# Expert rows of a PEER layer gathered as two transfers per tile, u halves ahead of v halves

**Profile.** The page is one execution under the profiler, slowest core; times in us unless marked ns, Lnnn a source line. Parts: engine busy times, 40 slices in busy tenths (PEclk is TensorE's granted clock), DMA queues, the critical chain, the costliest instruction groups (busy, mean ns, idle before and its releaser), DMA issues.

```text
span 497.4 us, 4042 instructions; the slowest of 8 cores (490.6 to 497.4 us)
## 1 busy us (share of the span) xinstructions
PE 370.1 (74%) x1256; PEld 194.4 (39%) x1256; DVE 346.6 (70%) x638; ACT 146.6 (29%) x256; POOL 179.3 (36%) x123
## 2 busy tenths in 40 slices
PE   0027599998987999866958767996599778877662
PEld 0025488787855556534636311331123112221110
DVE  2529656899877599989665769755874588474455
ACT  1023055437256266566351311210021101300010
POOL 2026028231227166148390422333233424232400
PEclk9999869998589799898586968999899979888998
DMA  7981899996759268779899799999999999999970
GB/s 205 302 268 53 228 295 323 316 342 200 211 185 301 86 221 262 253 238 294 280 321 333 227 311 339 336 335 337 341 322 344 339 329 318 346 324 326 335 280 21
DMA packets 24685, 137.05 MB, mean 276 GB/s; under 512 B 4564, under 2 KB 4692, under 8 KB 11224
## 3 DMA queue, kind: packets, MB, share of 16 engines
q1 hardware_dynamic: 13432, 69.49, 43.7%
q0 software_dynamic: 9216, 67.11, 40.2%
q10 hardware_dynamic: 2016, 0.19, 0.3%
HBM read 136.52 MB, written 0.26 MB: 275 GB/s over the span
## 4 chain that ended last, share of the span: by engine, by line
PE 37%; DMA 27%; DVE 24%; issue 8%; ACT 2%; ACTq 1%; POOL 1%; DVEq 0%
DMA expert_rows<-in_uv,expert_index 20%; PE banks L1500 10%; DVE cond_sums L666 5%; DMA token_mask<-in_valid 5%; PE banks L1151 4%; PE banks L1152 4%; PE banks L1153 4%; DVE weights_lo L797 3%; PE banks L1397 2%; PE banks L1294 1%; PE banks L1456 1%; DMA cond_raw<-in_w_cond 1%; PE banks L1139 1%; ACTq L397 1%; PE banks L1228 1%
## 5 line engine op out<-in xcount | busy, mean ns | idle before, releaser
L1500 PE MATMUL banks<-expert_rows,act_of_token 128*64 128x512 f32 x256 | 133.2, 657 | 46.6 <-DVE act_of_token L1081 46.4
L357 POOL TENSOR_TENSOR weights_lo<-weights_raw,weights_hi 128x1024 fp32r<-128x1024 f32 x36 | 96.3, 2688 | 105.0 <-ACT weights_hi L382 103.6
L367 POOL DMA_INDIRECT expert_rows<-in_uv,expert_index x64 | 69.4, 1084 | 144.0 <-PE banks L1500 126.1
L1092 DVE CUSTOM_DVE_ANT_0 expert_rows<-expert_rows,u_twice 128x1024 f32<-128x1024 f32 x64 | 78.3, 1224 | 61.2 <-DMA expert_rows<-in_uv,expert_index 61.0
L1500 PEld LDWEIGHTS banks<-expert_rows,act_of_token 128*64 128x64 f32 x256 | 34.0, 147 | 140.2 <-DVE act_of_token L1081 84.2
L666 DVE SCALAR_TENSOR_TENSOR cond_sums<-cond_raw,c_act,cond_sums 128x1024 f32<-128x1024 f32 x42 | 65.1, 1550 | 11.3 <-DMA cond_raw<-in_w_cond 10.8
L382 ACT ACTIVATE weights_hi<-weights_raw 128x1024 fp32r<-128x1024 f32 x58 | 59.3, 1051 | 22.4 <-PE banks L1397 12.2
L1151 PE MATMUL banks<-u_hi,weights_hi 128*128 128x512 f32 (+1 forms) x96 | 39.5, 412 | 12.3 <-DVE u_lo L693 12.3
L624 ACT ACTIVATE act<-h 128x1 f32<-128x1 f32 x64 | 12.3, 200 | 122.1 <-DVE h L1092 122.0
L797 DVE TENSOR_TENSOR weights_lo<-weights_raw,weights_hi 128x1024 fp32r<-128x1024 f32 x22 | 38.2, 1743 | 7.2 <-ACT weights_hi L382 6.9
L1152 PE MATMUL banks<-u_lo,weights_hi 128*128 128x512 f32 (+1 forms) x96 | 38.7, 403 | 0.0
(11 more groups left out here) (242 smaller groups left out, 482.8 us busy)
## 6 DMA issues: line engine op xcount, KB each, us to landing
weights_raw<-in_w_all SPq DMA_DIRECT2D x34, 1024.0 KB, 9.9
cond_raw<-in_w_cond SPq DMA_DIRECT2D x48, 512.0 KB, 8.4
xT<-in_w_all SPq DMA_DIRECT2D x3, 1024.0 KB, 8.3
xT<-in_xT SPq DMA_DIRECT2D x2, 1024.0 KB, 11.4
keys<-in_keysT SPq DMA_DIRECT2D x1, 1024.0 KB, 11.1
last_query_weights<-in_w_all SPq DMA_DIRECT2D x1, 1024.0 KB, 9.8
expert_rows<-in_uv,expert_index POOLq DMA_INDIRECT x64, 10.9
gate_rows<-in_b_cond SPq DMA_DIRECT2D x1, 512.0 KB, 18.6
```

The lines of the kernel that those rows point to most:

```text
L357: pool.tensor_tensor(wlo[:, q % PARTS, :], piece_raw(q), whi[:, q % PARTS, :].bitcast(F32), ALU.subtract).then_inc(s["lo_pool"], 1)
L367: pool.indirect_dma_start(uv[:, i % SLOTS, :], None, a["uv"], bass.IndirectOffsetOnAxis(ap=eidx[:, j, k:k + 1], axis=0))\
L1092: dve.tensor_tensor_reduce(u, u, xd[:, :], 1.0, 0.0, ALU.mult, ALU.add, hcol[:, i:i + 1])\
L1500: ins = pe.matmul(bank[2 + h][0:TOK, :], diag[:, i % 2, :], uv[:, i % SLOTS, D + h * 512:D + (h + 1) * 512], start=(i == 0), stop=(i == TI ...
```

**Old kernel.**

| | before |
|---|---|
| time, median of 3 runs | 503.28 us (502.08 to 507.1) |
| profiled execution: its own time | 499.15 us |
| span of its slowest core | 497.4 us |
| spans of the 8 cores | 490.6 to 497.4 us |
| PE busy | 370.1 us (74%) |
| DVE busy | 346.6 us (70%) |
| POOL busy | 179.3 us (36%) |
| DMA queue q0 (the gathers) | 9216 packets, 67.11 MB |
| DMA queue q1 (most other loads) | 13432 packets, 69.49 MB |

**Reference program.**

```python
def peer_ffn(u, w_query, sub_keys1, sub_keys2, expert_u, expert_v):
    ...
    e_idx = (jnp.take_along_axis(i1, top_ij // PEER_TOPK, axis=-1) * PEER_NKEYS
             + jnp.take_along_axis(i2, top_ij % PEER_TOPK, axis=-1))
    gate = jax.nn.softmax(top_s, axis=-1).astype(u.dtype)
    ...
    def block(args):
        xt, et, gt = args
        h = jnp.einsum('td,thkd->thk', xt, expert_u[et])
        act = jax.nn.gelu(h, approximate=False) * gt
        return jnp.einsum('thk,thkd->td', act, expert_v[et])
```

**Modification.** Each tile is fetched by two indirect transfers, 4 KB of each row at a time, into two arrays with six slots each and with semaphores of their own. The v half of a tile is issued behind the u half of the tile two further on. A u slot is taken again once the dot product of its tile is done, a v slot once its matmuls are. TensorE now waits for the v half itself. The rows in device memory keep their layout.

```diff
+V_BEHIND = 2
...
-                [("expert_rows", [P, SLOTS, 2 * D], F32)])
+                [("expert_u_rows", [P, SLOTS, D], F32), ("expert_v_rows", [P, SLOTS, D], F32)])
...
-        gathered = [sem(f"gathered{i}") for i in range(SLOTS)]
+        u_gathered = [sem(f"u_gathered{i}") for i in range(SLOTS)]
+        v_gathered = [sem(f"v_gathered{i}") for i in range(SLOTS)]
...
-                for i in range(TILES):
+                def expert_rows(rows, i, first, done):
                     j, k = i // TOPK, i % TOPK
-                    if k % 8 == 0:
-                        pool.wait_ge(s["eidx"], 2 * j + k // 8 + 1)
-                    if i >= SLOTS:
-                        pool.wait_ge(s["tile_mm"], i - SLOTS + 1)
-                    pool.indirect_dma_start(uv[:, i % SLOTS, :], None, a["uv"],
-                                            bass.IndirectOffsetOnAxis(ap=eidx[:, j, k:k + 1], axis=0))\
-                        .then_inc(gathered[i % SLOTS], 16)
+                    pool.indirect_dma_start(rows[:, i % SLOTS, :], None, a["uv"],
+                                            bass.IndirectOffsetOnAxis(ap=eidx[:, j, k:k + 1], axis=0),
+                                            element_offset=first).then_inc(done[i % SLOTS], 16)
+
+                for i in range(TILES + V_BEHIND):
+                    if i < TILES:
+                        if i % 8 == 0:
+                            pool.wait_ge(s["eidx"], i // 8 + 1)
+                        if i >= SLOTS:
+                            pool.wait_ge(s["dot"], i - SLOTS + 1)
+                        expert_rows(us, i, 0, u_gathered)
+                    v = i - V_BEHIND
+                    if v >= 0:
+                        if v >= SLOTS:
+                            pool.wait_ge(s["tile_mm"], v - SLOTS + 1)
+                        expert_rows(vs, v, D, v_gathered)
...
-                    dve.wait_ge(gathered[i % SLOTS], 16 * (i // SLOTS + 1))
-                    u = uv[:, i % SLOTS, 0:D]
+                    dve.wait_ge(u_gathered[i % SLOTS], 16 * (i // SLOTS + 1))
+                    u = us[:, i % SLOTS, :]
...
+                    pe.wait_ge(v_gathered[i % SLOTS], 16 * (i // SLOTS + 1))
                     pe.wait_ge(s["diag"], i + 1)
                     for h in range(2):
                         ins = pe.matmul(bank[2 + h][0:TOK, :], diag[:, i % 2, :],
-                                        uv[:, i % SLOTS, D + h * 512:D + (h + 1) * 512], start=(i == 0),
+                                        vs[:, i % SLOTS, h * 512:(h + 1) * 512], start=(i == 0),
                                         stop=(i == TILES - 1))
```

More of the change, by code:

```diff
@@ L164, in layer @@
             (xde, y, xtok, xdt, state, csb, prod, bsb, conv, ysq, ysc, rs, ymix, yparts, btm, cbm), \
-            (uv,) = region(
+            (us, vs) = region(
                 [("xT", [P, KD, WIN], F32), ("u1_hi", [P, KD, WIN], F32R), ("u1_lo", [P, KD, WIN], F32R)],
```

**Predicted.** The prediction took the kernel to be bound by the gathers from the 290th microsecond on. From 503.3 us it took off 3.4 us at the end and added 5 us for smaller packets: 505 us, range 498 to 518 us.

**Effect.** The kernel now needs 0.94% more time.

| | before | after |
|---|---|---|
| time, median of 18 runs each, taken together | 502.55 us (499.61 to 516.68) | 506.37 us (505.19 to 511.43) |
| profiled execution: its own time | 499.15 us | 509.48 us |
| span of its slowest core | 497.4 us | 507.7 us |
| q0 (the gathers): packets | 9216 | 18432 |
| q0: time its packets took, per engine, mean of 8 cores | 199.8 us | 207.1 us |

The ratio of the times is 1.0094, with a 95% interval of 1.0068 to 1.012: the change costs 4.7 us (0.0094 x 502.55). Some executions of a kernel fall into a slower state of the chip, and the ratio is taken over the others alone, so it differs from the 3.8 us between the two medians of the table. The two profiled executions exaggerate it, as that of before is 3.4 us under its median and that of after 3.1 us over its own. The packet time of q0 is its share of the span times the span, core by core.

A forecast was written before the change was run, and what follows sets the result against it.

The forecast's parts named there:

- the bytes of the gathers set the length of the expert stage: From the 290th microsecond: DMA engines busy for a share of 1.00 at 329 GB/s, so the 67 MB of rows bound it.
- slots freed earlier bring nothing: In the expert tiles: while the gathers' queue is never empty and bytes stay the same, earlier free slots gain no time.
- The first mis-sized step: Gathers throughout the expert stage: packets shrinking from 8 KB to 4 KB were to cost 5 us.
- an earlier stretch: 25 us with mostly 4 KB packets: 5.12 MB at 300 GB/s, 11% less than the gathers' 338; in full 22 us.
- The quarter: Share of the 22 us packet cost that was taken, 5 us, because that stretch also holds short, separate transfers.
- The other mis-sized step: End of the last tiles: only four matmuls, 1.8 us, behind the last v half, so they end 3.4 us earlier.

**Why the direction was right and the size too small.**

**What bounds the stage.** The forecast said that the bytes of the gathers set the length of the expert stage and that slots freed earlier bring nothing. This held. In the kernel after the 16 DMA engines are busy for 99.1% of the time between 290 and 485 us, and transfers land 16 us after their issue instead of 10.9 us: the earlier requests only stand longer in a queue that was never empty.

**The main cause of the 0.94% of time lost.** The DMA engines need longer for the same 67 MB once every 8 KB row is fetched as two 4 KB packets by two transfers. The packets took 199.8 us per engine before and 207.1 us after, in the mean of the cores. This was tested without the lag: with each v half issued right behind its u half, the kernel took 0.70% and, in a second comparison, 1.11% more than the kernel before, and on one chip its packet time rose by 5.7 us, from 197.6 to 203.3 us. In the trace's records an undisturbed 8 KB packet takes 309 ns, one of 4 KB 159 ns and one of 4 bytes 9 ns, before and after the change: 9 ns for each packet and 150 ns for each 4 KB. With 512 rows per engine the second packet of every row takes 4.6 us, and the 64 more completions per engine take 0.6 us; together 5.2 of the 5.7 us. Adding 64 tiny transfers to the kernel before, with the rows left at 8 KB, raised the packet time by 2.4 us, half of it the 9 ns of their own small packets, and the time by 0.34%, in another comparison by 0.77%. So the size of the packets is the larger part of the packet time, and the number of transfers a smaller one; how the execution time divides between them is not settled by these two comparisons.

The Trainium skill, page "DMA: Bandwidth & Descriptors", section "Why small descriptors are slow (HBM only)", gives each packet a fixed overhead of about 3 cycles beside one cycle per 32 bytes. By it 4 KB packets would need 131/128 and 8 KB packets 259/256 of the pure time, 1.2% more (an estimate from that page). The direction agrees; the size here is larger, as 318 ns in place of 309 ns are 2.9%. The same page's section "Bandwidth" advises batches of 1 MiB and more. Gathers of 1 MB had a busy rate of 340.0 GB/s and those of half a MB 331.5 GB/s, which goes the same way, but here the packets were halved with the batch, and the runs do not part the two.

**The first mis-sized step: the price of the packets.** The forecast took 5 us, a quarter of what the rate of an earlier stretch of the kernel before, with mostly 4 KB loads at 300 GB/s, would have meant. The packet time rose by 7.3 us in the two traces of the change and by 5.7 us without the lag: 5.2 us are the packets' own price, and 2.1 and 0.5 us are packets that took longer than the median. Taking the stretch over in full was given as 22 us, 11% of 200; but a rate of 300 in place of 338 GB/s is about 12.5% more time, 25 us, and a quarter of that is 6 us. It was right not to take it over in full: an undisturbed 4 KB packet of that stretch takes the same 159 ns as in the gathers, so its lower rate came mostly from packets that were held up (they took 221 ns in the mean, those of the gathers after the change 201 ns). The quarter was a guess that came out near the 5.2 us of the packets' own price, which the trace before already held in its 309 and 159 ns.

**The other mis-sized step: the end.** The forecast gave back 3.4 us, because only the last tile's four matmuls would stand behind the last v half. But the last three v halves land almost together, so a run of twelve matmuls, 5.36 us, ends the stage. In the mean of the cores the time from the last packet to the last matmul fell from 5.5 to 3.3 us: 2.2 us came back, not 3.4, and 1.1 us without the lag (5.5 to 4.4).

**What was not forecast: a ragged end.** The 16 DMA engines used to stop within 2.0 us of one another and now do so over 6.4 us. Of the 10.1 us by which the last packet comes later after the stage's start, 7.3 us are packet time, and 2.8 us are left, which the uneven end can account for. With four slots instead of six the engines stopped over 3.1 us and without the lag over 3.0 to 3.3 us, both with transfers that landed after 9 to 11 us instead of 16. But with u and v in two tables and no lag they stopped over 6.1 us at 11 to 13 us from issue to landing, so the depth of the queue is not the only cause. Four slots took 1.14% more than the kernel before, so curing the end did not cure the time.

**The sum.** In the profiled executions the stage grew by 7.9 us: 7.3 of packet time and 2.8 of uneven engines, less 2.2 at the end. The time grew by 4.7 us by the ratio; these two executions lie 3.4 us under and 3.1 us over their medians, so a part of the 7.9 us is chance. The forecast added 5 - 3.4, 1.6 us. It gave too little for the packets, nothing for the uneven engines, and too much back at the end, and all three errors go the same way. That its 505 us nevertheless lie 1.4 us from the measured 506.37 us is in part luck: the median that it started from, 503.3 us, was 0.7 us above the one over all 18 runs.

**What stays open.** Whether the lag of two tiles costs or gains time: with it the changed kernel came out at 1.0094 and 1.0130, without it at 1.0070 and 1.0111, and the intervals overlap. Also open is the part of the place in device memory. With u and v in two tables and no lag the kernel took 2.1% more than the kernel before, more than any kernel with the halves side by side. Against the changed kernel on the same chip its stage was 5.6 us longer: 2.0 us of packet time, 1.1 us at the end and 2.5 us in which not all engines had work. No run here explains this.

**What to carry to other kernels.**

In this stage the DMA engines were busy nearly all the time and moved the same bytes, and fetching part of a tile earlier did not shorten it; only the piece behind the last landing shrank, and that was worth 1.1 to 2.2 us here. Against it stood the price of smaller packets and more transfers on every byte, 2.9% of the packet time here. That price can be read before the change is made, from what single packets of either size take in the trace (309 and 159 ns here); the rate of another stretch held other delays too. Look at share and rate together: a share of 0.99 at a lower rate is lost time that no wait shows.

**What the runs showed that was not expected.**

A gather cut by rows into two transfers of 64 partitions each, with packets still at 8 KB, moved 221 GB/s in the mean of the cores where the kernel before moved 332.9 to 335.9 GB/s, and made the kernel 21% slower. The Trainium skill, page "DMA: Bandwidth & Descriptors", section "Rules for kernel authors", says "Don't bother" of two transfers to disjoint partition halves, because they share the same engines and serialize. The run agrees with the advice and shows a price: the median 8 KB packet took 605 ns instead of 309 ns, and the packet time of the gathers went to 309.2 us per engine. Why a packet takes twice as long when only 64 partitions are written is not shown.

A second observation is that the 16 engines can drift apart: with the changed kernel they finished over 6.4 us at a landing time of 15 to 16 us, with the kernel before over 2.0 us at one of 11 us. With two tables they finished over 6.1 us at 11 to 13 us, so a short queue alone does not keep them together.
